# A hybrid decoder layer: the recurrent stage in 64x64 tiles, and the mixing of the attention outputs placed between its products

## The chip, the cores and the metric

The kernel runs on one core of a Trainium2 chip. The metric is the device time of one execution in microseconds. The engines are TensorE (PE; its weight loads are shown apart, as PEld), VectorE (DVE), ScalarE (ACT), GpSimd (POOL) and SyncE (SP), whose queue issues nearly all loads. They run on their own and wait for each other by semaphores.

## What is computed

One layer on 256 tokens of width 1024, batch 1, all in fp32:

```
h = rms_norm(x); z = h @ w_in                       # all branches and gates in one projection
A: RWKV-7, 8 heads of 64: per token  S = S*w + (S a) b' + v k',  y = S r    (scan over 256 tokens)
B: dilated attention, 3 groups (window, dilation) of 4 heads of 64, merged over the groups
C: cross-attention, 4 heads of 128, into 256 memory tokens
mixed = g0*(yA @ p_rwkv) + g1*(yB @ p_dil) + g2*(yC @ p_mem)      # g = sigmoid of z's 3072 gate columns
x = x + mixed @ w_out
x = x + MoE(rms_norm(x))                            # 32 experts, top 4, 1024 -> 2048 -> 1024
```

The scan over tokens is done in chunks of 64: with A (the decayed -kk), B, K and R of a chunk, (I - AB')^-1 is built up by squaring a strictly triangular 64x64 matrix N six times (levels), X collecting the product of the I + N^(2^n). From X come W and Z, so that a chunk is U = W S + Z, and S moves on by B'U + K'V.

## The kernel before

Each engine has an order written out by hand; there is no scheduler. The parts are, in order: the projections; norms; the attention; the turning of the RWKV inputs into token rows; four rounds; the chunk chain; the outputs; the tail (group norm and mixing); the output projection and the routing; the experts.

*Chunks of weights.* `mixer_sync` loads 43 chunks of 1 MB into a ring of six slots; chunk n waits until chunk n-6 is used (`wait_used`). Behind them `early_loads` issues the first eight of the experts' 192 loads of 2 MB (32 experts, six chunks each), five into memory that the recurrent stage has left, three into the ring. From then on each load waits for a slot that an expert has used.

*Gates.* The 12 chunks of the gate projection are cut into 48 quarters of four matmuls of 256 columns (`gate`, L919), and a table, GATE_PLACES, puts them between other products of PE, where PE would wait for ACT and DVE. They accumulate in bank 0. The places are the norms (6 quarters), the attention's units (20), the levels (24, two behind the first level of a round) and the chain (4).

*Attention.* 16 units (kind, head, half of the tokens), first eight of the memory kind, then eight dilated ones. In each PE makes the scores of the next unit (L932 or L938), turns the probabilities (L951), multiplies with the values (L962 or L967); between these DVE takes the maximum and ACT the exponential.

*Rounds.* The eight units of the recurrent stage are pairs of heads (q = 0, 1) by halves of the tokens (two chunks, d = 0, 1); a round has two of them, e = 0, 1. A 64x64 matrix of each chunk stands on the diagonal of a 128x128 one, and the rest is zero by the masks. PE forms the grams (L1001 to L1005; the head's 64 rows as row half of the array, and a wait for the other half between, `row_tile_done`), then six levels: Q and N are squared (L1023, L1024) and X is multiplied (L1026). After each level ACT copies Q and N back (L800) and DVE adds to X (L606). Then come the value products (L1035), Z, W and Y0 (L1045 to L1047), each with a copy by DVE.

*Chain.* For each of four chunks: U from the state (L1058, four matmuls of each row half with a wait between), a gate quarter, the state's update (L1069, L1070), and DVE between them. Then the outputs (L1077, L1084).

*Tail.* The mean over a head by a matmul with ones (L1092), mix(0), the variance (L1119), ACT's root, five operations of DVE, and the other five `mix` (L1111): each makes four blocks of 256 tokens by 128 columns of one product with p_mem, p_dil or p_rwkv, and `mix_out` multiplies with the gates and adds into hT. Then follows the output projection (L1133).

## Time and profile before

| | us |
|---|---|
| median of three runs | 1498.09 |
| the runs | 1489.59, 1498.09, 1499.89 |
| the profiled execution | 1489.42 |
| its span | 1487.4 |
| first expert product starts at | 553.13 |

The profiled execution is near the fastest run; its own time is 2.0 us more than its span. The mean granted clock of TensorE over the span is 0.982 of full speed. Times in the rows are from the start of the span. A row of the timeline merges neighbouring instructions of one line: its start, the time it takes in all, the engine, line and operation, out<-in, their shapes and count, and in brackets how long the engine stood idle before it and what ended that. fp32 matmuls have two records each. In the shapes, 64*64 are the rows and columns of the array in use.

### The profile page before, as it was taken

The numbers are of one execution on the slowest core, as the hardware profiler recorded it, in microseconds if no ns is written. First come the engines' busy times: TensorE is split into PE (matmuls) and PEld (weight loads), VectorE is DVE, ScalarE is ACT, GpSimd is POOL, SyncE is SP. The second block draws the span as 40 slices with busy tenths as digits, with TensorE's granted clock in tenths as the row PEclk, the third lists the DMA queues.
The fourth block names the chain that finished last, engine by engine and source line by source line (L and its number), as shares of the span: only waits on it lengthen the run. The fifth ranks groups of instructions, "written<-read, shape, count | busy, mean of one in ns | idle before, by whom it ended". The sixth has DMA issues, their size and how long they took to land.

```text
span 1487.4 us, 19711 instructions
## 1 busy us (share of the span) xinstructions
PE 1365.2 (92%) x8186; PEld 762.6 (51%) x8186; DVE 367.2 (25%) x814; ACT 313.9 (21%) x491; POOL 15.7 (1%) x51
## 2 busy tenths in 40 slices
PE   6999989999989989989989999999998999999897
PEld 5887867788877763333333333334333333333332
DVE  3336855222223441121111112112112111111111
ACT  2131122411111021131122122122113112211221
POOL 3000000000000000000000000000000000000000
PEclk9999999999899979999999999999999999999999
DMA  8534321110112848999999999999999999999995
GB/s 283 169 118 142 113 85 58 57 58 29 34 52 66 345 166 319 425 428 428 427 427 427 430 427 428 428 428 429 428 428 428 428 427 429 429 428 427 428 428 252
DMA packets 71192, 453.17 MB, mean 305 GB/s; under 512 B 4121, under 2 KB 43117, under 8 KB 46573
## 3 DMA queue, kind: packets, MB, share of 16 engines
q1 hardware_dynamic: 70384, 450.90, 74.0%
q0 software_dynamic: 704, 1.61, 0.3%
q8 instruction: 35, 0.57, 0.2%
q14 instruction: 9, 0.07, 0.0%
q10 hardware_dynamic: 60, 0.01, 0.0%
HBM read 451.46 MB, written 1.05 MB: 304 GB/s over the span
## 4 chain that ended last, share of the span: by engine, by line
PE 80%; DMA 9%; DVE 4%; issue 4%; ACT 3%; ACTq 0%; DVEq 0%; SPq 0%
PE banks L1566 24%; PE banks L1579 14%; PE banks L860 8%; PE banks L919 6%; DMA arena<-w 4%; DMA shared_arena<-w 4%; PE banks L1556 4%; PE banks L1537 3%; PE banks L1589 2%; PE banks L858 2%; PE banks L1133 2%; PE banks L1111 2%; ACT arena L1457 1%; PE banks L1026 1%; PE banks L1023 1%
## 5 line engine op out<-in xcount | busy, mean ns | idle before, releaser
L1566 PE MATMUL banks<-shared_arena 128*64 128x512 f32 x1280 | 294.8, 609 | 3.1 <-DMA shared_arena<-w 2.4
L1382 DVE TENSOR_TENSOR arena<-banks,shared_arena 128x512 f32<-128x512 f32 x64 | 44.0, 687 | 739.1 <-PE banks L1589 739.1
L1566 PEld LDWEIGHTS banks<-shared_arena 128*64 128x64 f32 x1280 | 90.2, 137 | 197.5 <-issue 189.0
L1566 PE MATMUL banks<-arena,shared_arena 128*64 128x512 f32 x768 | 171.6, 595 | 3.0 <-DMA arena<-w 3.0
L1579 PE MATMUL banks<-shared_arena 128*64 128x512 f32 x640 | 146.2, 597 | 16.7 <-DVE arena L1356 11.1
L1457 ACT ACT_TABLE_LOAD x32 | 41.1, 1283 | 481.2 <-PE banks L1566 481.2
L1566 PEld LDWEIGHTS banks<-arena,shared_arena 128*64 128x64 f32 x768 | 53.3, 137 | 116.9 <-issue 109.2
L860 PE MATMUL banks<-arena 128*128 128x256 f32 x480 | 107.8, 387 | 0.8 <-DVE arena L442 0.8
L860 PEld LDWEIGHTS banks<-arena 128*128 128x128 f32 x480 | 93.4, 195 | 16.2 <-issue 1.9
L919 PE MATMUL banks<-arena 128*128 128x256 f32 x384 | 95.2, 396 | 1.6 <-DVE shared_arena L618 0.8
L1579 PE MATMUL banks<-arena,shared_arena 128*64 128x512 f32 x384 | 87.7, 598 | 5.2 <-DVE arena L1356 5.2
L1579 PEld LDWEIGHTS banks<-shared_arena 128*64 128x64 f32 x640 | 46.0, 136 | 86.4 <-issue 74.3
L1589 PE MATMUL banks<-arena 128*128 128x128 f32 x256 | 42.3, 308 | 40.3 <-ACT arena L1457 40.3
L919 PEld LDWEIGHTS banks<-arena 128*128 128x128 f32 x384 | 72.6, 197 | 13.1 <-issue 2.8
L1589 PEld LDWEIGHTS banks<-arena 128*128 128x128 f32 x256 | 35.7, 209 | 69.5 <-ACT arena L1457 66.6
L1556 PE MATMUL banks<-shared_arena 64*128 64x512 f32 x256 | 63.6, 614 | 1.0 <-ACT shared_arena L1472 1.0
L1537 PE MATMUL banks<-shared_arena 128*128 128x64 bf16 x1584 | 54.1, 193 | 1.1 <-DVE shared_arena L1312 1.1
L1537 PEld LDWEIGHTS banks<-shared_arena 128*128 128x128 bf16 x1584 | 53.4, 98 | 1.6 <-DVE shared_arena L1312 1.2
L1579 PEld LDWEIGHTS banks<-arena,shared_arena 128*64 128x64 f32 x384 | 27.1, 136 | 48.1 <-issue 42.4
L800 ACT ACTIVATE shared_arena<-banks 128x512 f32<-128x512 f32 x40 | 23.9, 597 | 101.7 <-PE banks L1024 53.8
L1556 PEld LDWEIGHTS banks<-shared_arena 64*128 64x128 f32 x256 | 22.0, 185 | 42.4 <-issue 42.4
L1462 ACT ACT_TABLE_LOAD x32 | 41.1, 1283 | 0.6
(327 smaller groups left out, 1280.1 us busy)
## 6 DMA issues: line engine op xcount, KB each, us to landing
shared_arena<-w SPq DMA_DIRECT2D x120, 2048.0 KB, 24.9
arena<-w SPq DMA_DIRECT2D x72, 2048.0 KB, 25.3
arena<-w_in SPq DMA_DIRECT2D x30, 1024.0 KB, 5.2
arena<-w_mem_kv SPq DMA_DIRECT2D x4, 1024.0 KB, 4.9
arena<-w_out SPq DMA_DIRECT2D x4, 1024.0 KB, 5.0
arena<-p_mem SPq DMA_DIRECT2D x2, 1024.0 KB, 5.0
arena<-p_rwkv SPq DMA_DIRECT2D x2, 1024.0 KB, 5.0
arena<-x SPq DMA_DIRECT2D x1, 1024.0 KB, 4.9
```

What stands on the lines that cost most here:

```text
L858: ins = mm(o, src[:, k, q * P:(q + 1) * P], w[:, k, :], start=(k == 0), stop=(k == KD - 1))
L860: ins = mm(o, w[:, k, q * P:(q + 1) * P], src[:, k, :], start=(k == 0), stop=(k == KD - 1))
L919: ins = mm(bank(0)[:, q * SEQ:(q + 1) * SEQ], w[:, k, q * P:(q + 1) * P], hT[:, k], start=(k == 0), stop=(k == KD - 1))
L1111: ins = mm(o, w[:, k, (wm + mt) * P:(wm + mt + 1) * P], yt[:, k], start=(k == 0), stop=(k == kn - 1))
L1382: tt(cut(g.hb.rearrange("p a n -> p (a n)"), k=8), cut(bank(TURN_BANK[h]), k=8), bias.unsqueeze(2).broadcast_to([P, 8, CAP]), ALU.add).the ...
L1457: nc.scalar.activation(g.hsb[:, h], bank(H_BANK[h]), ACT.Copy, scale=slot_root) \
L1462: nc.scalar.activation(g.hs, g.hg, ACT.Silu, scale=SWIGLU_ALPHA).then_inc(sem("silu_set"), 1)
L1537: ins = mm(bank(GATHER_BANK)[:, k * CAP:(k + 1) * CAP], src[:, i, k * P:(k + 1) * P], g.sel[:, i, :], start=(n == 0 and i == 0), stop=(n = ...
L1556: mm(bank(2 * i + h), g.selT[r, i * P:(i + 1) * P], g.ye[r, :], start=False, stop=True, skip_group_check=True)
L1566: ins = mm(bank(H_BANK[h])[CAP * gr:CAP * gr + CAP, :], g.x_cols[:, k, :], w[:, k % 2, h, gr], start=(k == 0), stop=(k == KD - 1))
L1579: ins = mm(bank(Y_BANK)[CAP * gr:CAP * gr + CAP, :], act_of, w[:, kk, 512 * gr:512 * gr + 512], start=(c == W1C and kk == 0), stop=(c == C ...
L1589: ins = tr(bank(TURN_BANK[h])[:, at:at + P], g.hsb[:, h, 2 * t + two::4], ident)
```

## The change

*Compact matrices.* Q, N, X and the others are no longer 128x128 with zeros, but hold the two chunks' 64x64 matrices in rows 0 to 63 and 64 to 127 of 64 columns. Every product of the rounds is cut into 64x64 tiles of the array: rows d to columns d (diagonal tiles) in the levels and value products, rows q to columns d in the grams, rows d to columns q for W and Y0. The evacuations have half the columns, and masks of 64 columns are copied once (tile_s and others). The grams have no wait between row halves. DVE copies the value products of both units first, and then Z, W and Y0 of both.

*Gate places.* Norms 8; one in each memory unit and one in each dilated unit; in rounds 0 to 2 one behind the grams, one behind each of five levels, one behind the value products (`inner`); in round 3 one behind the grams and the first two levels; none in the chain.

*Halves.* The mixing with p_mem and p_dil becomes eight halves of two blocks of 128 columns (HALVES), in bank 1: halves 0 and 1 (memory) in round 3, behind level 4 and the value products; 2 and 3 (memory) and 4 and 5 (dilated) in the four chunks of the chain; 6 and 7 (dilated) behind the outputs. A memory half has eight matmuls of 256 columns, a dilated one four. The tail keeps the two mixes with p_rwkv. The outputs use U and mrb by row half d, with a wait after each.

PE at a level of a round, before (L919 is a gate quarter):

```order
L919 MATMUL banks<-arena 128x256 x4
L1023 MATMUL banks<-shared_arena 128x128
L1024 MATMUL banks<-shared_arena 128x128
L1026 MATMUL banks<-shared_arena 128x128
L1023 MATMUL banks<-shared_arena 128x128
L1024 MATMUL banks<-shared_arena 128x128
L1026 MATMUL banks<-shared_arena 128x128
...
L919 MATMUL banks<-arena 128x256 x4
```

and changed (L950 is the gate, L1072 the squares, L1075 the product with X):

```order
L950 MATMUL banks<-arena 128x256 x4
L1072 MATMUL banks<-shared_arena 64x64 x4
L1075 MATMUL banks<-shared_arena 64x64 x2
L1072 MATMUL banks<-shared_arena 64x64 x4
L1075 MATMUL banks<-shared_arena 64x64 x2
L1072 MATMUL banks<-shared_arena 64x64 x4
L1075 MATMUL banks<-shared_arena 64x64 x2
L1072 MATMUL banks<-shared_arena 64x64 x4
L1075 MATMUL banks<-shared_arena 64x64 x2
L950 MATMUL banks<-arena 128x256 x4
```

Each square and each product with X is now two of 64x64, one for each row half; the gate keeps its place.

PE from the last level of a round to the next round's first, before:

```order
L919 MATMUL banks<-arena 128x256 x4
L1026 MATMUL banks<-shared_arena 128x128 x4
L1035 MATMUL banks<-shared_arena 128x64 x4
L1045 MATMUL banks<-shared_arena 128x64
L1046 MATMUL banks<-shared_arena 64x128
L1047 MATMUL banks<-shared_arena 64x128
L1045 MATMUL banks<-shared_arena 128x64
L1046 MATMUL banks<-shared_arena 64x128
L1047 MATMUL banks<-shared_arena 64x128
L1045 MATMUL banks<-shared_arena 128x64
L1046 MATMUL banks<-shared_arena 64x128
L1047 MATMUL banks<-shared_arena 64x128
L1045 MATMUL banks<-shared_arena 128x64
L1046 MATMUL banks<-shared_arena 64x128
L1047 MATMUL banks<-shared_arena 64x128
L1001 MATMUL banks<-shared_arena 128x128
```

and changed (L1086 value products, L1098, L1104, L1105 Z, W and Y0, L1053 grams, L1072 level 0):

```order
L950 MATMUL banks<-arena 128x256 x4
L1075 MATMUL banks<-shared_arena 64x64 x8
L1086 MATMUL banks<-shared_arena 64x64 x8
L950 MATMUL banks<-arena 128x256 x4
L1098 MATMUL banks<-shared_arena 64x64 x4
L1104 MATMUL banks<-shared_arena 64x64
L1105 MATMUL banks<-shared_arena 64x64
L1104 MATMUL banks<-shared_arena 64x64
L1105 MATMUL banks<-shared_arena 64x64
...
L1098 MATMUL banks<-shared_arena 64x64 x4
...
L1105 MATMUL banks<-shared_arena 64x64
L1053 MATMUL banks<-shared_arena 64x64 x40
L950 MATMUL banks<-arena 128x256 x4
L1072 MATMUL banks<-shared_arena 64x64 x16
```

A gate now stands between the value products and Z, and another behind the grams.

PE in the second chunk of the chain, before (L919 is a gate quarter), and changed (L1116 is U, L1037 a half, L1127 and L1128 the state's update):

```order
L1070 MATMUL banks<-shared_arena 64x64
L1058 MATMUL banks<-shared_arena 64x64 x8
L919 MATMUL banks<-arena 128x256 x4
L1069 MATMUL banks<-shared_arena 64x64
```

```order
L1128 MATMUL banks<-shared_arena 64x64
L1116 MATMUL banks<-shared_arena 64x64 x8
L1037 MATMUL banks<-shared_arena,arena 128x256 x8
L1127 MATMUL banks<-shared_arena 64x64
```

The half has eight matmuls where the quarter had four.

PE from the outputs to the output projection, before (L1111 is mix) and changed (L1037 halves 6 and 7, L1153 mean, L1168 variance, L1163 mix, L1184 projection):

```order
L1084 MATMUL banks<-shared_arena 64x64 x16
L1077 MATMUL banks<-shared_arena 64x128 x8
L1084 MATMUL banks<-shared_arena 64x64 x16
L1092 MATMUL banks<-shared_arena 128x512 x2
L1111 MATMUL banks<-shared_arena,arena 128x256 x16
L1119 MATMUL banks<-shared_arena 128x512 x2
L1111 MATMUL banks<-shared_arena,arena 128x256 x64
L1133 MATMUL banks<-arena 128x256 x32
```

```order
L1144 MATMUL banks<-shared_arena 64x64 x16
L1037 MATMUL banks<-shared_arena,arena 128x256 x8
L1153 MATMUL banks<-shared_arena 128x512 x2
L1168 MATMUL banks<-shared_arena 128x512 x2
L1163 MATMUL banks<-shared_arena,arena 128x256 x32
L1184 MATMUL banks<-arena 128x256 x32
```

Forty-eight of the eighty matmuls of `mix` have left this place, eight of them to stand ahead of the mean.

The diff, cut to its core:

```diff
@@ -80,8 +80,14 @@
+HALVES = [(gb, 4 * n + 2 * half, chunk, kn, 2 * half + (0 if gb == 2 else 4 * n))
+          for gb, kn, chunks in ((2, 4, (C_PMEM, C_PMEM + 1)), (1, 2, (C_PDIL, C_PDIL)))
+          for n, chunk in enumerate(chunks) for half in range(2)]
+HALF_PLACES = {("level", 3, 4): (0,), ("inner", 3): (1,), ("chain", 0): (2,), ("chain", 1): (3,), ("chain", 2): (4,),
+               ("chain", 3): (5,), ("outputs", 0): (6, 7)}
...
@@ -112,15 +118,15 @@
-GATE_PLACES = {("norms", 0): 6}
+GATE_PLACES = {("norms", 0): 8}
 for _u, _unit in enumerate(UNITS):
-    GATE_PLACES["attention", _u, 0] = 1 if _u >= 10 else 0
+    GATE_PLACES["attention", _u, 0] = 1 if _unit[0] == "mem" else 0
     GATE_PLACES["attention", _u, 1] = 1 if _unit[0] == "dil" else 0
 for _r in range(4):
+    GATE_PLACES["grams", _r] = 1
     for _lv in range(LEVELS - 1):
-        GATE_PLACES["level", _r, _lv] = 2 if _lv == 0 else 1
-for _c in range(NCH):
-    GATE_PLACES["chain", _c] = 1
+        GATE_PLACES["level", _r, _lv] = 1 if _r < 3 or _lv < 2 else 0
+    GATE_PLACES["inner", _r] = 1 if _r < 3 else 0
...
@@ -358,9 +366,10 @@
+            elif n < C_PRWKV:
+                sp.wait_ge(sem("half_done"), max(m for m in range(8) if HALVES[m][2] == n) + 1)
             elif n < C_OUT:
-                last = max(q for q in range(len(MIX)) if MIX_CHUNKS[q][0] == n)
-                sp.wait_ge(sem("mix_done"), last + 1)
+                sp.wait_ge(sem("mix_done"), n - C_PRWKV + 1)
...
@@ -579,6 +588,31 @@
+        def half_out(place):
+
+            for m in HALF_PLACES.get(place, ()):
+                gb, first, _, _, _ = HALVES[m]
...
+                if gb == 2:
+                    tt(dst, w, gates, ALU.mult).then_inc(sem("half_out"), 1)
+                else:
+                    t = g.kT[:, 2 * (m % 2):2 * (m % 2) + 2]
+                    tt(t, w, gates, ALU.mult).then_inc(sem("half_out"), 1)
+                    dve.wait_ge(sem("half_out"), m + 1)
+                    tt(dst, dst, t, ALU.add).then_inc(sem("half_mixed"), 1)
...
@@ -793,17 +823,18 @@
+                    nc.scalar.activation(g.qxn[:, e].rearrange("p q j n -> p (q j n)"), bank(2 + 3 * e)[:, 0:4 * L],
+                                         ACT.Copy).then_inc(sem("q_updated"), 1)
...
@@ -987,6 +1018,26 @@
+        def half(place):
+
+            for m in HALF_PLACES.get(place, ()):
+                gb, first, n, kn, at = HALVES[m]
...
+                for mt in range(2):
+                    for k in range(kn):
+                        ins = mm(bank(1)[:, mt * SEQ:(mt + 1) * SEQ], w[:, k, (at + mt) * P:(at + mt + 1) * P],
+                                 yt[:, k], start=(k == 0), stop=(k == kn - 1))
...
@@ -1017,34 +1065,44 @@
                     for q in range(2):
-                        Q, N = (g.qxn4[:, e, q, j] for j in range(2))
-                        o = bank(b)[:, q * SEQ:(q + 1) * SEQ]
-                        if lv < LEVELS - 1:
-                            mm(o[:, 0:P], N, Q, start=True, stop=True)
-                            ins = mm(o[:, P:2 * P], Q, N, start=True, stop=True)
+                        for j in range(2 if lv < LEVELS - 1 else 0):
+                            at = (2 * q + j) * L
+                            for rd in rows:
+                                Q, N = (g.qxn[rd, e, q, k] for k in range(2))
+                                ins = mm(bank(b)[rd, at:at + L], (N, Q)[j], (Q, N)[j], start=True, stop=True)
                         if lv:
-                            ins = mm(bank(b + 1)[:, q * P:(q + 1) * P], N, g.xx4[:, e, q], start=True, stop=True)
+                            for rd in rows:
+                                ins = mm(bank(b + 1)[rd, q * L:(q + 1) * L], g.qxn[rd, e, q, 1], g.xx[rd, e, q],
+                                         start=True, stop=True)
```

## Rows read from the trace of the kernel before

**Rows 1.** The profile page, part 1: busy time, share of span, instructions of each engine.
```profile
PE 1365.2 (92%) x8186; PEld 762.6 (51%) x8186; DVE 367.2 (25%) x814; ACT 313.9 (21%) x491; POOL 15.7 (1%) x51
```

**Rows 2.** Windows by stage: busy of each engine, granted clock, DMA share, GB/s.
```profile
281.50:431.00 149.50, 141.36 (x960) 128.39 (x960) 40.92 (x117) 31.08 (x48) 0.00 (x0) 0.95 0.13 43
311.10:347.20 36.10, 33.86 (x242) 30.75 (x242) 10.40 (x30) 6.57 (x11) 0.00 (x0) 1.00 0.10 30
431.80:454.80 23.00, 19.88 (x178) 15.16 (x178) 5.04 (x10) 0.00 (x0) 0.00 (x0) 0.78 0.01 1
600.00:1460.00 860.00, 796.96 (x4982) 311.86 (x4980) 124.40 (x390) 187.35 (x270) 0.00 (x0) 1.00 1.01 428
```

**Rows 3.** Timeline of SyncE's queue, its weight loads.
```profile
502.70 34.21 SPq L1190 DMA_DIRECT2D arena<-w  x3
559.01 26.32 SPq L1197 DMA_DIRECT2D shared_arena<-w  x5
```

**Rows 4.** Timeline at the first expert (start, length, engine, line, wait).
```profile
553.13 3.68 PE L1566 MATMUL banks<-shared_arena 128*64 128x512 f32 x8 [0.69 <-ACT shared_arena L1442]
```

**Rows 5.** Timeline of one level, first round.
```profile
300.39 1.89 PE L919 MATMUL banks<-arena 128*128 128x256 f32 x8
...
302.12 0.39 PE L1023 MATMUL banks<-shared_arena 128*128 128x128 f32 x2
...
304.80 1.89 PE L919 MATMUL banks<-arena 128*128 128x256 f32 x8
```

**Rows 6.** Timeline of the chunk chain, first chunks, small tiles.
```profile
433.74 0.20 PEld L1069 LDWEIGHTS banks<-shared_arena 64*64 64x64 f32 x4 [0.33 <-issue]
...
434.02 0.33 PE L1069 MATMUL banks<-shared_arena 64*64 64x64 f32 x4
...
434.14 0.33 PE L1070 MATMUL banks<-shared_arena 64*64 64x64 f32 x4
...
436.64 0.54 PEld L1058 LDWEIGHTS banks<-shared_arena 64*64 64x64 f32 x8 [0.20 <-PE banks L1058]
437.25 2.39 PEld L919 LDWEIGHTS banks<-arena 128*128 128x128 f32 x8
```

**Rows 7.** Timeline between two units' grams, row halves.
```profile
319.80 0.27 PE L1004 MATMUL banks<-shared_arena 64*128 64x128 f32 x1
...
319.81 0.37 PE L1001 MATMUL banks<-shared_arena 64*128 64x128 f32 x1
```

**Rows 8.** Timeline of PE, memory units of the attention.
```profile
213.15 0.60 PE L932 MATMUL banks<-shared_arena 128*128 128x256 f32 x2
214.08 0.44 PE L951 MATMUL banks<-arena,shared_arena 128*128 128x128 f32 x2 [0.33 <-DVE shared_arena L575]
...
215.54 0.60 PE L932 MATMUL banks<-shared_arena 128*128 128x256 f32 x2
```

**Rows 9.** The chain of waits, dilated units 10 to 12, scores.
```profile
237.40 1.49 PE banks L938 x6
...
250.31 1.49 PE banks L938 x6
```

**Rows 10.** Timeline of the chunk chain, second chunk.
```profile
435.91 1.41 PE L1058 MATMUL banks<-shared_arena 64*64 64x64 f32 x16 [0.98 <-DVE shared_arena L635]
...
440.29 0.30 PEld L1069 LDWEIGHTS banks<-shared_arena 64*64 64x64 f32 x4 [0.65 <-issue]
...
442.94 1.41 PE L1058 MATMUL banks<-shared_arena 64*64 64x64 f32 x16 [0.97 <-DVE shared_arena L635]
```

**Rows 11.** Timeline of the tail.
```profile
461.94 0.69 DVE L642 TENSOR_TENSOR shared_arena<-shared_arena,banks 128x512 f32<-128x512 f32 x1 [2.82 <-PE banks L1084]
...
474.15 1.11 ACT L807 ACTIVATE shared_arena<-banks,arena 128x1024 f32<-128x1024 f32 x1 [17.36 <-PE banks L1119]
...
482.71 1.23 DVE L676 TENSOR_TENSOR shared_arena<-shared_arena 128x1024 f32<-128x1024 f32 x1
...
505.25 15.77 PE L1133 MATMUL banks<-arena 128*128 128x256 f32 x64 [2.58 <-DVE arena L668]
```

More of the change, by code:

```diff
@@ L579, in mixer_vector @@
         attention_out(len(UNITS) - 1)
+        for tile, msk in ((g.tile_s, g.mask_s), (g.tile_l, g.mask_l), (g.tile_i, g.mask_i), (g.tile_one, ident)):
+            for d in range(2):
+                r = slice(d * L, (d + 1) * L)
+                ins = nc.vector.tensor_copy(tile[r, :], msk[r, r])
+        own.link(ins)
+        def half_out(place):
+            for m in HALF_PLACES.get(place, ()):
+                gb, first, _, _, _ = HALVES[m]
+                if m == 0:
+                    dve.wait_ge(sem("gates_out"), C_PMEM - C_GATE)
+                    dve.wait_ge(sem("raw_gates_set"), 1)
+                dve.wait_ge(sem("half_done"), m + 1)
+                dst = hT[:, first:first + 2]
+                w = cut(bank(1), k=2)
+                gates = g.gates[:, 8 * gb + first:8 * gb + first + 2]
+                if gb == 2:
[5 more added lines that the diff above has]
+                    tt(dst, dst, t, ALU.add).then_inc(sem("half_mixed"), 1)
         nc.vector.memset(g.S_hist[:, 0], 0.0)
@@ L629, in mixer_vector @@
                     .then_inc(sem("u_set"), 1)
+            half_out(("chain", c))
             if c == NCH - 1:
@@ L676, in mixer_vector @@
         tt(g.y_rwkv, g.y_rwkv, g.gT, ALU.mult).then_inc(sem("y_rwkv_set"), 1)
-        for q in range(1, len(MIX)):
+        for q in range(len(MIX)):
             mix_out(q)
@@ L795, in mixer_scalar @@
         for r in range(4):
+            gates_out(("grams", r), ACT.Sigmoid)
             for lv in range(LEVELS - 1):
@@ L1062, in mixer_tensor @@
                 ins.then_inc(sem("u_done"), 1)
-            gate(("chain", c))
+            half(("chain", c))
             pe.wait_ge(sem("u_set"), c + 1)
@@ L1074, in mixer_tensor @@
         for i in range(NT):
-            for h in range(RH):
-                q, hp = h % 2, h // 2
-                ins = mm(bank(4 + i)[rows[q], hp * P:(hp + 1) * P], g.U[:, i, h * HD:(h + 1) * HD],
-                         g.mrb[:, 8 * i + h], start=(h < 2), stop=False, skip_group_check=True)
-            row_tile_done(ins)
+            for d, rd in enumerate(rows):
+                for h in range(RH):
+                    q, hp = h % 2, h // 2
+                    at = hp * P + d * L
+                    ins = mm(bank(4 + i)[rows[q], at:at + L], g.U[rd, i, h * HD:(h + 1) * HD],
+                             g.mrb[rd, 8 * i + h], start=(h < 2 and d == 0), stop=False, skip_group_check=True)
+                row_tile_done(ins)
             for h in (0, 2, 4, 6, 1, 3, 5, 7):
@@ L1088, in mixer_tensor @@
             ins.then_inc(sem("y_done"), 1)
+        half(("outputs", 0))
         pe.wait_ge(sem("y_summand"), 1)
```

157 lines of the change are left out of this document (79 added, 78 removed).

## The prediction, made before the changed kernel had run

> **What bounds the kernel now.** I read the page first, then the table by stage, the issues of the weight loads, and last the timeline of TensorE (PE) in the recurrent stage. PE is busy in 92% of the span, which by itself says little [rows 1]. The stages differ: from 600 to 1460 us the DMA share is 1.01 at 428 GB/s; in the four rounds of the recurrent stage it is about 0.1, and PE is busy in 94% of a round [rows 2]. The expert weights come in 32 x 6 = 192 loads of 2 MB. Eight are issued ahead of the experts, the other 184 from 559.01 on, each when a slot has been used [rows 3]. 184 x 2.097 MB / 428 GB/s = 902 us, and 559 + 902 = 1461, where the full DMA share ends. So DMA sets the time of the experts: 934 us from the first up matmul at 553.13 [rows 4] to the end of the span. A microsecond gained ahead of 553 is one at the end, if the eight slots are full by then. They are: the last waits for the fourth output projection, which keeps its place, and is issued by 536.9 [rows 3], 16 us ahead; a load at 428 GB/s takes 4.9.
>
> **What a matmul costs.** An fp32 matmul is two records. A gate quarter (four matmuls of 256 columns) takes 1.73 us (300.39 to 302.12), a level of two units 4.41 (300.39 to 304.80) [rows 5]: the quarter and 12 matmuls of 128x128 at 0.22, with no gap. A 64x64 matmul of 64 columns, always in the same tile of the array, runs at 0.058 us a record (L1058: eight loads in 0.54, the last of them 0.13 long). Where the column half changes (L1069, L1070), four records take 0.115: 0.029 each [rows 6]. Different row halves overlap as well: L1004 and L1001, of two units, start 0.01 apart [rows 7], where each record of such matmuls has 0.11 to itself otherwise. Diagonal tiles, which differ in both, are shown nowhere. Bounds 0.029 and 0.058 a record; I take 0.029, since both ways of overlap are shown singly.
> The Trainium skill ("TensorEngine Tiling (Array Packing)", Performance Considerations) gives every matmul some 60 cycles of overhead and warns against tiling a dimension that is small already. If that were a floor of the whole array, two passes of 60 cycles at 2.4 GHz would be 0.050 us a record (an estimate from that page), and the gain below would come down to nothing. The alternating rows at 0.029 speak against such a floor.
>
> **A round, part by part.** Before: 36.1 us; the four, from the first gram (281.5) to the last state product (431.0), 149.5 at a mean granted clock of 0.95 [rows 2]. That is 5 more than four times 36.1: the clock is at its low level for a while in the last.
> After: 120 level matmuls, 8 for the value products, 24 for state and output, 40 grams: 192, or 384 records, x 0.029 = 11.1. Seven gate quarters x 1.73 = 12.1, one more than before; the fourth round has three and two memory halves of 3.46, as much. Changing from full-width matmuls to 64x64 tiles costs 0.33 (L1069's wait on "issue"), back 0.07 (437.18 to 437.25) [rows 6]: 0.4 x 7 = 2.8. Waits 1.5: the grams for three copies of VectorE (DVE), and levels 3 and 4 of the fourth round, which have no gate as cover. Gone are the wait between the row halves of the grams and PE's wait between two units' products, since both units' value copies now lie under a new gate. The evacuations have half the columns, and each has the other unit's matmuls and a gate as cover (2.4 us); with the gate gone they would be the bound.
> Sum 27.5 a round, 110 for four. I add 5 for a spell of low clock like the fourth round's: 115, **-34**. At 0.058 a record a round is 38.6.
>
> **What is moved.** Attention: two more quarters ahead of the first scores, on the path, +3.5. The eight memory units get one each. A unit has a period of 2.39 (L932 to L932) and waits for DVE and ScalarE (ACT); PE's own sequence with a quarter in it is 0.43 (scores) + 1.73 + 1.46 (L951 to L932) = 3.6 [rows 8]: +1.2 each, +9.8. Six dilated units lose one of their two; a pair takes 12.9 with all four, PE going from piece to piece [rows 9]. -1.73 each at most; I take -1.6, -9.6. Together **+4**, bounds +1 and +8.
> Chunk chain: 23.0 now, at a clock of 0.78 [rows 2]. Four quarters leave it, two memory halves (3.46 each) and two dilated halves (1.73) enter. What is no gate in a chunk is 442.94 - 435.91 - (440.29 - 437.25) = 4.0 [rows 6, 10]. The first chunk has no product with the old state (half of that), and the last no update: 2.2 + 4.0 + 4.0 + 1.3 + 10.4 = 21.9, and 0.7 for what the changes of tiles and a dilated half's two operations on DVE stick out. 22.6 is at full clock; each memory half at half the clock adds up to 3.5. I take **+1**, bounds -2 and +7. The outputs in two row halves have two more waits: **+0.6**.
> Tail: 43.3 now, from the last output (461.94) to the first projection (505.25) [rows 11]. After: half 1.9, DVE 0.7, half 1.9, sums 1.7, three DVE operations 2.8, variance 1.7: 472.7, where ACT now starts at 474.15, as mix(0) stands ahead of it. To the end of DVE's five steps 9.8 (474.15 to 483.94), then 32 mix matmuls x 0.433 = 13.9 in place of 40, and two DVE operations of 1.23: 498.9, -6.3. PE comes out of a wait there, and the projection after such a wait took 15.77 for 64 records of 0.216 (13.9) [rows 11], so +1.9: **-4**. SyncE's queue issues the first five expert loads behind the last dilated half, under this tail; its loads of p_rwkv and w_out wait for chunks that are used earlier than before. GpSimd's bias loads wait for the last mixing product, as before.
>
> **Sum:** 4 - 34 + 1 + 0.6 - 4 = -32.4. The profiled execution took 1489.4; the runs took 1489.6, 1498.1 and 1499.9, median 1498.1. Such a spread is the execution's, so I count from the middle of the two levels, 1493.8: **1461**.
>
> **Rivals.**
> 1. *Diagonal tiles take turns.* In a level they write to one bank from different row halves, and no row shows that: L1069 and L1070 share their rows, L1004 and L1001 write to different banks [rows 6, 7]. Each record 0.058, a round 38.6, four 154 to 159: with the rest +6 to +11, 1500 to 1505. Chance 0.07. The Trainium skill (the same page, Restrictions and Gotchas) says that different row tiles cannot access the same bank simultaneously.
> 2. *PE is fed too slowly.* 0.029 is shown over 32 records; a round has up to 128 without a gate. At 0.045, a value between the bounds, a round is 33.6, the sum -8: 1486. Chance 0.08.
> 3. *A spell of low clock in every round,* as in the fourth now: 15 more, 1476. Chance 0.11.
> 4. *The clock falls and stays down: slower.* In the chain, where small tiles and waits fill half the time, it is 0.78 [rows 2]. At the low level (1.2 GHz) gates and records double and the change of tiles costs 0.65 [rows 10]: 53 a round, four 210, +62 in all, 1556. It decides from some 36% of the rounds' work at that level (36.7 a round). Against it: full-width gates fill half of each level. Chance of slower by over 1%: 0.04.
> 5. *Nothing arrives at the end,* as a slot or a load is late: 1494. Chance 0.02.
> The forecast keeps 0.68. The range runs from -48 (no spell, waits hidden, attention and chain at their lower bounds) to rivals 2 and 3: **1446 to 1487**. A measurement of this kernel tells about 1% from no change: faster 0.80, within 1% 0.14, slower 0.06.
>
> **What would show it.** Level rows of four records in 0.115, a level's period 3.5, rounds of 27 to 28, memory units at 3.6, the first up matmul near 521 and 934 us behind it, a granted clock near 1.0 in the rounds. A period of 4.9 is rival 1; small matmuls slower than 0.115 at full clock, the more the longer their run, are rival 2; gates of 3.46 are rivals 3 and 4. If the first up comes early and the end does not, my reading of the experts is wrong.

## The result, and the profile after

The changed kernel takes 1438.45 us (median of four runs, 1436.58 to 1439.8), the kernel before 1498.99 beside it (four runs, 1489.59 to 1500.41): a ratio of 0.9634, 95% interval 0.9600 to 0.9669. That is 60 us less, where the forecast was 37 less than the median then known (1498.09 to 1461); the measured time lies below the range of 1446 to 1487. The profiled execution took 1438.93 us, with a span of 1436.9 and a mean granted clock of 0.985; the profiled one of before took 1489.42. So 50.5 us of the 60 can be followed from trace to trace, and 10 are between before's profiled execution and its usual runs.

The end moved with the start of the experts, as [rows 3, 4] were read. Timeline at the first up product and of SyncE's queue, after:

```profile
502.64 1.12 PE L1617 MATMUL banks<-shared_arena 128*64 128x512 f32 x2 [0.69 <-ACT shared_arena L1493]
...
453.62 32.54 SPq L1241 DMA_DIRECT2D arena<-w  x3
508.25 26.26 SPq L1248 DMA_DIRECT2D shared_arena<-w  x5
```

553.13 became 502.64 (-50.5), and 934.3 us lie behind it in both kernels. The first eight slots are issued by 486.2, 16 us ahead, as before.

Windows by stage, after (the columns as in [rows 2]: busy time and records of PE, PEld, DVE, ACT, POOL, granted clock, DMA share, GB/s): the four rounds, one round, the chain, the tail, and projection with routing.

```profile
285.75:383.40 97.65, 96.59 (x1760) 81.31 (x1760) 29.04 (x117) 22.88 (x48) 0.00 (x0) 1.00 0.20 67
312.00:336.72 24.72, 24.37 (x441) 20.35 (x441) 7.24 (x31) 5.03 (x12) 0.00 (x0) 1.00 0.26 87
384.50:408.00 23.50, 20.16 (x192) 16.41 (x192) 7.72 (x14) 0.00 (x0) 0.00 (x0) 0.93 0.25 82
...
415.30:456.20 40.90, 25.25 (x89) 18.06 (x89) 17.69 (x18) 6.22 (x6) 0.00 (x0) 0.83 0.72 291
456.20:502.60 46.40, 41.26 (x246) 36.88 (x246) 20.94 (x57) 9.06 (x28) 1.53 (x3) 0.86 0.38 137
```

| stage | before | after | moved | forecast |
|---|---|---|---|---|
| ahead of the first gram | 281.5 | 285.75 | +4.2 | +4 |
| four rounds | 149.5 | 97.7 | -51.8 | -34 |
| chain, with the step into it | 23.8 | 24.6 | +0.8 | +1 |
| outputs | 7.1 | 7.3 | +0.2 | +0.6 |
| tail | 43.3 | 40.9 | -2.4 | -4 |
| projection and routing | 47.9 | 46.4 | -1.5 | 0 |

The rounds are 17 to 18 off. The last two rows are each some 1.5 off, in opposite directions; the others are within a microsecond. Here is a level of the second round in the timeline of TensorE (start, length, engine, line; L950 is a gate quarter, L1072 squares, L1075 products with X):

```profile
314.79 1.99 PE L950 MATMUL banks<-arena 128*128 128x256 f32 x8
316.72 0.45 PE L1072 MATMUL banks<-shared_arena 64*64 64x64 f32 x8
317.00 0.28 PE L1075 MATMUL banks<-shared_arena 64*64 64x64 f32 x4
317.11 0.40 PE L1072 MATMUL banks<-shared_arena 64*64 64x64 f32 x8
317.35 0.28 PE L1075 MATMUL banks<-shared_arena 64*64 64x64 f32 x4
...
318.26 1.99 PE L950 MATMUL banks<-arena 128*128 128x256 f32 x8
```

From 314.79 to 318.26 is 3.47 (forecast 3.5). Eight records of L1072 and four of L1075 take 317.35 - 317.00 = 0.35: 0.029 each, or four in 0.116, as forecast. The grams of the same round stand apart:

```profile
310.45 1.41 PE L1053 MATMUL banks<-shared_arena 64*64 64x64 f32 x80 [0.35 <-DVE shared_arena L655]
311.79 0.48 PE L950 MATMUL banks<-arena 128*128 128x256 f32 x1
```

A record alone is 0.22 long, so 80 records start within 1.41 - 0.22 = 1.19: 0.015 each, half of the forecast. The memory units of the attention have a period of 3.57 (218.50 - 214.93; forecast 3.6):

```profile
214.93 0.60 PE L963 MATMUL banks<-shared_arena 128*128 128x256 f32 x2
...
218.50 0.60 PE L963 MATMUL banks<-shared_arena 128*128 128x256 f32 x2
```

### The profile page after: what moved, and what is told of

It is laid out like the page before. It is cut to its first block, busy times and chain, and to the rows that moved or that the text cites. A ratio compares the mean times of both kernels' runs of the same rounds, so it can differ in the third digit from the quotient of the medians.

```text
span 1436.9 us, 21327 instructions
## 1 busy us (share of the span) xinstructions
PE 1311.5 (91%) x8986; PEld 709.1 (49%) x8986; DVE 357.2 (25%) x828; ACT 305.1 (21%) x491; POOL 15.9 (1%) x51
## 4 chain that ended last, share of the span: by engine, by line
PE 80%; DMA 10%; issue 4%; ACT 3%; DVE 3%; ACTq 0%; DVEq 0%; SPq 0%
PE banks L1617 25%; PE banks L1630 14%; PE banks L891 8%; PE banks L950 6%; DMA arena<-w 5%; DMA shared_arena<-w 5%; PE banks L1607 4%; PE banks L1588 3%; PE banks L1640 3%; PE banks L889 2%; PE banks L1184 2%; PE banks L1037 2%; PE banks L1072 1%; ACT arena L1508 1%; PE banks L1163 1%
## 5 line engine op out<-in xcount | busy, mean ns | idle before, releaser
L1630 PE MATMUL banks<-shared_arena 128*64 128x512 f32 x640 | 146.2, 597 | 16.7 <-DVE arena L1407 11.1
L950 PE MATMUL banks<-arena 128*128 128x256 f32 x384 | 92.5, 386 | 0.8 <-ACT shared_arena L793 0.8
L950 PEld LDWEIGHTS banks<-arena 128*128 128x128 f32 x384 | 70.1, 190 | 11.7 <-issue 1.9
L1523 ACT ACTIVATE shared_arena<-banks 128x512 f32<-128x512 f32 x32 | 19.1, 597 | 102.7 <-PE banks L1630 102.7
```

What stands on the lines that cost most here:

```text
L950: ins = mm(bank(0)[:, q * SEQ:(q + 1) * SEQ], w[:, k, q * P:(q + 1) * P], hT[:, k], start=(k == 0), stop=(k == KD - 1))
L1630: ins = mm(bank(Y_BANK)[CAP * gr:CAP * gr + CAP, :], act_of, w[:, kk, 512 * gr:512 * gr + 512], start=(c == W1C and kk == 0), stop=(c == C ...
```

## The experiments

The versions ran in four sets, each beside runs of the kernel before, and times are compared within one set where that can be. The kernel before had medians of 1494.72 (13 runs), 1490.45, 1499.31 and 1489.90 (seven each) in them, and 1484.96 to 1501.57 over all of them.

### The kernel before again: where a longer execution loses its time

No edit.

> The kernel before, profiled once more, to see what lies between its runs of 1489.6 and those of 1498 to 1500. Theory A (the low clock spell of round 3 is a matter of chance, and the slow level has more such spells): the four rounds take 144 to 160 us, different from the 149.5 of the first profile, while the experts take 934 us from the first up matmul to the end again. Theory B (the two levels lie in the DMA of the experts): the first up matmul is at 553 +-2 again and the experts take up to 944.

This execution took 1499.7 us, 10.3 more than the profiled one of before. Its windows: the four rounds, the second round, and 14 us within that.

```profile
281.40:437.00 155.60, 147.55 (x961) 134.07 (x962) 41.94 (x121) 31.06 (x48) 0.00 (x0) 0.91 0.12 41
310.90:347.10 36.20, 34.80 (x207) 31.48 (x206) 9.56 (x28) 5.37 (x9) 0.00 (x0) 0.81 0.09 30
317.00:331.00 14.00, 13.58 (x61) 12.14 (x62) 5.04 (x15) 0.60 (x1) 0.00 (x0) 0.51 0.01 2
```

The clock was at its lower level (1.2 GHz) for 13.7 us twice in the rounds, from 317 on and again from 358. The rounds took 155.6 in place of 149.5 [rows 2], and the first up product came at 562.2 in place of 553.1, with 935 behind it. So most of the 10 us are low clock, 6 of them in the rounds: theory A. Ahead of the first gram this execution had a spell of 17.1 us at the low level in the attention, from 207.5 on, and the profiled one of before had none there; but it came to the attention 3.7 us earlier (the last norm's product at 189.76 for 193.42), so that both reach the first gram at the same time.

### The tiles alone

All 64x64 tiles and compact matrices, but gate places, mixing and chain as before.

```diff
-HALF_PLACES = {("level", 3, 4): (0,), ("inner", 3): (1,), ...}
-    GATE_PLACES["grams", _r] = 1
+    GATE_PLACES["grams", _r] = 0
-        GATE_PLACES["level", _r, _lv] = 1 if _r < 3 or _lv < 2 else 0
-    GATE_PLACES["inner", _r] = 1 if _r < 3 else 0
+        GATE_PLACES["level", _r, _lv] = 2 if _lv == 0 else 1
+for _c in range(NCH):
+    GATE_PLACES["chain", _c] = 1
```

> The changed kernel's tiles and compact matrices, with the gate places, the six mixes in the tail and the chain of the kernel before. Theory A (the tiles give nearly all): a round of 25 to 26 us instead of 36.1, the four 101 to 103 instead of 149.5, nothing else moves: first up matmul at 505 to 508, time 45 to 50 us under the kernel before, ratio 0.967 to 0.970. Theory B (a good part comes from the places, since the tiles alone bare DVE's and ACT's copies): a round of 30 or more, first up matmul at 525 or later, ratio 0.98 or more.

Measured: 1441.03 us (1438.38 to 1443.63), ratio 0.9643 (0.9585 to 0.9701). The tiles are worth nearly the whole gain: theory A, with a round a little shorter than its 25 to 26. The four rounds, and one of them:

```profile
282.90:381.30 98.40, 90.38 (x1728) 76.27 (x1728) 28.06 (x116) 22.40 (x48) 0.00 (x0) 1.00 0.18 58
317.50:342.20 24.70, 22.61 (x434) 19.08 (x433) 7.24 (x30) 4.44 (x12) 0.00 (x0) 1.00 0.24 85
```

The period is 24.7 with six gate quarters, where the changed kernel has 24.72 with seven. PE was busy for 22.61 here and 24.37 there: the seventh quarter fills waits of 1.8 us. It costs nothing in its new place, but a round doesn't get shorter by it either. The quarter was worth something only where it came from. The smaller evacuations came together with the tiles, and no run takes the two apart.

### The places alone

The 128x128 matrices of before, with the gate places, the halves and the order of DVE's copies of the changed kernel.

```diff
+    GATE_PLACES["grams", _r] = 1
-        GATE_PLACES["level", _r, _lv] = 2 if _lv == 0 else 1
+        GATE_PLACES["level", _r, _lv] = 1 if _r < 3 or _lv < 2 else 0
+    GATE_PLACES["inner", _r] = 1 if _r < 3 else 0
-            gate(("chain", c))
+            half(("chain", c))
```

> The kernel before with its 128x128 matrices, but with the changed gate places, the halves of the mixing, and the value copies of both units first. Theory A (places are worth little by themselves): rounds 0 to 2 at 35 to 36 us (one gate quarter more, two waits of DVE less), attention +4, tail -2: 0 to 8 us under the kernel before, ratio 0.995 to 1.0. Theory B (places are worth 15 us or more, as they keep the clock up): ratio 0.99 or less, and no stretch of low clock in the rounds.

Measured: 1482.1 us (ten runs, 1472.56 to 1486.68), ratio 0.9914 (0.9884 to 0.9944): -13, between the two theories. The four rounds, from the first gram to the last product, and one of them:

```profile
283.24:423.70 140.46, 140.00 (x992) 128.37 (x992) 42.46 (x119) 31.50 (x48) 0.00 (x0) 1.00 0.15 51
312.50:347.60 35.10, 34.99 (x251) 32.08 (x249) 10.48 (x31) 7.17 (x12) 0.00 (x0) 1.00 0.18 61
```

PE is busy for all of a round but 0.1 us, and the clock stays at 1.00 through the four, 9.0 us shorter than in [rows 2]. Some 4 us of that is the period (35.1 for 36.1), as theory A had it, and some 5 the spell of low clock, as theory B had it. In the rounds the two parts of the change don't add up: -51.1 for the tiles and -9.0 for the places, -51.8 together. Both take away waits and, it seems (there is one trace of each), the same low clock; behind the tiles there is little left for the places to win.

### The levels by row half

All products of a level on row half 0 first, then all on row half 1, so that diagonal tiles follow each other only at the switch.

```diff
-                            for rd in rows:
+                for rd in rows:
+                    for q in range(2):
+                        for j in range(2 if lv < LEVELS - 1 else 0):
```

> The changed kernel, but in each level and unit all products of rows 0 to 63 are issued first, then all of rows 64 to 127, instead of alternating. Theory A (matmuls begin in the order of issue, so tiles overlap only when neighbours differ): 0.058 us a record within a run, a level's two units 2.8 us instead of 1.39, a round 31 to 32 instead of 24.7, first up matmul at 526 to 532. Theory B (the second half's products start early out of the queue): 0.029 a record on the whole, rounds of 24.7 to 25.5.

One execution took 1455.27 us, 17 more than the changed kernel, with a period of 28.58 in place of 24.72. A level of it (L1074 is the product with X):

```profile
319.04 1.99 PE L950 MATMUL banks<-arena 128*128 128x256 f32 x8
320.97 0.44 PE L1072 MATMUL banks<-shared_arena 64*64 64x64 f32 x4
321.25 0.28 PE L1074 MATMUL banks<-shared_arena 64*64 64x64 f32 x2
321.37 0.45 PE L1072 MATMUL banks<-shared_arena 64*64 64x64 f32 x6
...
323.16 0.28 PE L1074 MATMUL banks<-shared_arena 64*64 64x64 f32 x2
323.37 1.99 PE L950 MATMUL banks<-arena 128*128 128x256 f32 x8
```

The 48 records of a level now start between 320.97 and 323.22, 0.047 each where they were 0.029. That the products of different row halves run beside each other, in one bank, is thus shown by taking it away; but not to the full 0.058 of theory A, as the next half's first records start among the last of the former (L1072 and L1074 in the rows are mixed at each switch). Both theories missed the number (A had a period of 31 to 32, B of 24.7 to 25.5), and A had the sign.

### The grams over two tiles in place of four

```diff
-                for m, (left, right) in enumerate(...):
-                    for q in range(2):
+                for q in range(2):
+                    for m, (left, right) in enumerate(...):
```

> The grams of a round written one row half after the other, so that four records in turn go to two tiles (two column halves of one row half) in place of four tiles; all else as in the changed kernel. Theory A (four tiles on the array work side by side, two at half that rate): the 80 records of a round's grams take 0.029 each, 2.3 us in place of 1.2; the period of a round is 24.7 + 1.1 = 25.8 us, the time 1438 + 4.5 = 1443. Theory B (the grams were short because DVE's copies came early or because the gates beside them overlap, and the number of tiles has no part in it): the grams stay at 1.2 us, period 24.7, time 1438.

```profile
336.51 2.03 PE L1053 MATMUL banks<-shared_arena 64*64 64x64 f32 x80 [0.35 <-DVE shared_arena L655]
```

2.03 - 0.22 = 1.81 for 80 records, 0.023 each, and a period of 25.34: +0.62 a round, where A said +1.1 and B nothing. With two tiles in turn and overlap only where a unit or row half changes, the rate is between 0.015 and 0.029. So four tiles in turn are what made the grams short, though the size lies between the theories. The whole execution took 1449.15, 10 more than the changed kernel, but only 2.5 of it is in the rounds: the trace has 20.5 us of low clock in the chain and outputs (see the repeat below).

### Thin gates

Leaves part of the gate projections out: one matmul of each quarter in the rounds is issued, in place of four.

```diff
-                for k in range(k0, k0 + KD // 2):
+                thin = place[0] in ("grams", "level", "inner")
+                for k in range(k0, k0 + (1 if thin else KD // 2)):
```

> Leaves part of the gate projections out: of the four matmuls of each gate quarter placed in the grams, levels and inner products of the rounds one is issued. So the rounds consist mostly of 64x64 matmuls, with 0.43 us of full-width matmuls where 1.73 were. Theory A (the granted clock in the rounds holds because the full-width gates fill most of them; small tiles alone let it fall, the slower rival of the prediction): the clock falls to the low level in the rounds, records of small tiles take 0.058 in pairs of tiles, and a period is well above the 24.7 - 7 x 1.30 = 15.6 us that leaving work out would give, 20 or more. Theory B (the clock holds with small tiles as well): full clock in the rounds, and a period of 15.6 to 18 us, the more above 15.6 the more the evacuations of DVE and ScalarE, no longer covered, are waited for. The span from the first gram to the last state product then falls from 97.7 to 65 to 75 us.

Its window of a round, and the second half of level 0 and a later level in its timeline (L951 is the gate):

```profile
297.58:314.46 16.88, 15.57 (x406) 12.44 (x406) 7.24 (x30) 5.04 (x12) 0.00 (x0) 1.00 0.38 127
```

```profile
302.42 0.68 PE L1073 MATMUL banks<-shared_arena 64*64 64x64 f32 x16 [0.64 <-DVE shared_arena L633]
...
309.55 0.70 PE L951 MATMUL banks<-arena 128*128 128x256 f32 x2
310.18 0.45 PE L1073 MATMUL banks<-shared_arena 64*64 64x64 f32 x8
...
311.73 0.70 PE L951 MATMUL banks<-arena 128*128 128x256 f32 x2
```

The clock held at 1.00 through rounds of mostly small tiles, and the period was 16.89: theory B, 1.3 above what leaving work out gives. So the fall of the clock that rival 4 of the prediction feared doesn't come even with most of the full-width work gone, and what was said against it (full-width gates fill half of each level) wasn't needed to hold the clock. In such a level the evacuations need no more cover than the other unit's matmuls and 0.4 us of a gate: its period is 2.18 (3.47 less 1.29), so that at this length they are not yet the bound, as the prediction had it for no gate at all. They are in level 0, where PE now waits 0.31 and 0.64 us for DVE behind the grams: that is 0.95 of the 1.3.

### Four halves in the tail

This and the versions behind it start from the changed kernel.

```diff
-... ("chain", 2): (4,), ("chain", 3): (5,), ("outputs", 0): (6, 7)}
+... ("mean", 0): (4,), ("variance", 0): (5, 6, 7)}
+HALF_BANK = (1, 1, 1, 1, 1, 0, 1, 0)
```

> Of the eight dilated halves (1.73 us each) four move from the chunk chain and the outputs into the tail, where PE waits for DVE and ScalarE: half 4 ahead of the variance, halves 5, 6, 7 behind it. All else as in the changed kernel. Theory A (the halves 4 to 7 lie on the path in chain and outputs, and lie under DVE's and ScalarE's steps in the tail, where they also keep the granted clock up): chain -2, outputs and tail together -4 to -6, the first up matmul near 495 us, and the time 1430 (1427 to 1433), ratio to the kernel before 0.957. Theory B (in the tail the two operations of DVE on each half come into DVE's own chain, which is the bound there, and take back what PE gains): time 1436 to 1440, ratio 0.963.

Measured: 1434.09 us (1433.35 to 1436.67), ratio 0.9616 (0.9562 to 0.9670), between the two theories. The repeat of the changed kernel below has the same 20.5 us of low clock in chain and outputs. Against it, chain and outputs went from 37.0 to 35.0 (theory A's 2), and the tail from 41.6 to 39.6: 4 in all, where A had 6 to 8. Part of the tail's 2 is clock: the spell at the low level there is 6.8 us long for 10.2. The windows of chain with outputs and of the tail, in this version:

```profile
379.60:414.60 35.00, 28.88 (x304) 24.57 (x304) 7.98 (x18) 0.00 (x0) 0.00 (x0) 0.73 0.19 61
414.60:454.20 39.60, 28.99 (x107) 21.88 (x106) 20.28 (x22) 4.94 (x5) 0.00 (x0) 0.85 0.62 254
```

### And the row halves by turns in the chain

```diff
-                for h in (0, 2, 4, 6, 1, 3, 5, 7):
+                for h in range(RH):
-                    ins = mm(bank(2)[cr, h * HD:(h + 1) * HD], ...)
-                    if h == 6:
-                        row_tile_done(ins)
+                    ins = mm(bank(4 + q)[cr, hp * HD:(hp + 1) * HD], ...)
```

> As the version with four dilated halves in the tail, and the chain's products with the old state in two banks, one for each row half, so that they go to the two row halves by turns without a wait between them; the second part of the outputs goes to the row halves by turns as well, in one bank at the same partitions as before. Theory A (row halves by turns overlap as in the levels, and the three waits between row halves in the chain and one in the outputs go): a further -3 to -4 us ahead of the first up matmul, time 1426 to 1427. Theory B (the waits between row halves were hidden under what DVE does, so that they are worth nothing): the same time as the version with the halves alone, within 1 us.

Measured: 1431.03 us (1428.99 to 1432.55), ratio 0.9601 (0.9546 to 0.9655), 3.1 less than the version ahead of it in the same set: the difference of theory A (3 to 4), though the time itself is above its 1426 to 1427. The product with the old state takes 0.68 in place of 1.41 [rows 10]:

```profile
390.12 0.68 PE L1121 MATMUL banks<-shared_arena 64*64 64x64 f32 x16 [0.97 <-DVE shared_arena L677]
```

### Filled waits, and the changed kernel again

20 + 9 + 9 matmuls of 128x128, whose results nobody reads, in three waits of PE.

```diff
+        def fill(o, n):
+            for _ in range(n):
+                mm(o[:, 384:512], ident, ident, start=True, stop=True)
+        fill(bank(2), 20)
         pe.wait_ge(sem("y_rwkv_set"), 1)
         for q in range(len(MIX)):
             mix(q)
+        fill(bank(7), 9)
...
+        g.fill(bank(6), 9)
         pe.wait_ge(sem("chosen_set"), 1)
```

> The version with four halves in the tail and the chain's row halves by turns, and idle waits of PE filled with 128x128 matmuls whose results nobody reads: 20 (4.3 us at full clock) before the mixing of the attention outputs, where PE waits 5.9 us for DVE, 9 (1.9 us) before the output projections, where it waits 2.6, and 9 before the routing's positions, where it waits 2.7. Theory A (PE's waits are what brings the granted clock down in the tail and again before the experts): the spells near 427 and 482 us go or shrink, the 64 mixing records take 14 us in place of 16, the first up matmul comes near 494.5, the expert stage is 2 to 3 us shorter (931 to 932 in place of 930.7 to 934.3 behind the first up), time 1426 to 1428 where the version without the fill took 1431.0. Theory B (the clock falls for the load of the chip before, or on a count of its own, and not for the waits): the spells stay, and at the low level the fill takes twice its time, 8.6 us in a wait of 5.9: time 1431 to 1435.

> The changed kernel a second time, beside the others on the same chip. Theory A (in the kernel before the runs differ by spells of low clock in the rounds and the chain; in the changed kernel the rounds have none, so that only spells in the start, the chain, the tail and before the experts are left): rounds of 24.72 us again, 97.7 in all, and runs within 8 us of each other near 1438, where those of the kernel before lie up to 15 apart; a spell of 10 to 20 us in the chain would add 4 to 7 us to it. Theory B (the low clock comes at any place, by the chip's own doing): spells in the rounds as well, a period above 25 in one or more, and runs as far apart as those of the kernel before.

With the filled waits: 1424.82 us (1422.71 to 1426.87), ratio 0.9507 (0.9468 to 0.9546); the changed kernel beside it 1440.48 (1434.63 to 1444.82), 0.9603 (0.9560 to 0.9646). Groups of TensorE in the tail, without the fill and with it (busy us, mean ns of one | idle time before it):

```profile
L1163 PE MATMUL banks<-shared_arena,arena 128*128 128x256 f32 x64 | 15.5, 407 | 5.9 <-DVE shared_arena L711 5.9
```

```profile
L1163 PE MATMUL banks<-shared_arena,arena 128*128 128x256 f32 x64 | 14.1, 381 | 1.5 <-DVE shared_arena L711 1.5
L1168 PE MATMUL banks<-arena 128*128 128x128 f32 x50 | 5.9, 275 | 0.0
```

The 64 mixing records are back at full clock (14.1), and the spell of low clock at 427 is gone. It is gone in all three traces with these waits filled, and all eight traces without the fill that have only the mixing with p_rwkv behind this wait have one. So in the tail it is the wait that brings the clock down. The Trainium skill says the same ("TensorE: Matmul & The Clock Gate", Part 1): a gate lets the array's clock through at half or full rate by how busy TensorE has been lately. These traces agree, in the tail and, below, in the chain.

Ahead of the experts that isn't shown: the spell there went from 13.7 us to 6.8, with 3.4 more in the first expert, but a second trace of the same version, below, has 13.7 again. The time is 6 us less than that of the version without the fill, from the medians of two sets; between the profiled executions it is 2.3 (1428.99 to 1426.69), and 4.7 to the second one (1424.30), of which 3.7 lie ahead of the attention, where no fill is.

The repeat of the changed kernel: its rounds and chain with outputs.

```profile
285.70:383.50 97.80, 96.25 (x1740) 80.85 (x1732) 29.67 (x121) 22.37 (x48) 0.00 (x0) 1.00 0.21 68
...
383.00:420.00 37.00, 32.37 (x320) 26.99 (x320) 10.68 (x22) 0.00 (x0) 0.00 (x0) 0.77 0.18 58
```

Theory A in the rounds, 24.71 each at a clock of 1.00. In chain and outputs there are 20.5 us of low clock (in the first profile 3.4), which cost 5.4 us more there. The runs lie 10 us apart, where theory A had up to 8 and those of before lay 16; the first four runs of the changed kernel lay 3 apart.

### Filled waits in the chain

```diff
+                fill(bank(7), 3)
                 pe.wait_ge(sem("s_set"), c)
...
+            if c >= 2:
+                fill(bank(7), 2)
             pe.wait_ge(sem("u_set"), c + 1)
...
+        fill(bank(7), 6)
         pe.wait_ge(sem("y_summand"), 1)
```

> The version with the filled waits, and filled waits in the chunk chain too: 3 matmuls of 128x128 that nobody reads (0.65 us) ahead of each chunk's product with the old state, where PE waits 1.1 us, 2 ahead of the state products of chunks 2 and 3, where it waits 0.99 us, and 6 ahead of the mean of the outputs, where it waits 1.6. In the trace of the version with the filled waits a spell of low clock of 17.1 us begins in the chain at 399.4, behind 4.4 us in which PE was busy for less than half. Theory A (waits and small tiles together bring the clock down there): the spell in the chain goes or shrinks to 3.4, the outputs run at full clock, the first projection starts 5 to 7 us earlier in place of 447.7, time 1418 to 1420. Theory B (the fill doesn't hold the clock, and each fill puts a change of tiles of 0.3 us on the path, or twice that at the low level): the spell stays, time 1425 to 1428.

> The version with the filled waits a second time, on the same chip as the one with the filled chain, so that the two are compared directly. Every theory: near 1424.8 us again (1422 to 1427), with a spell of low clock of 10 to 20 us in the chain.

Windows of the chain with outputs, of projection with routing, and of the first expert; with the filled chain, and then without:

```profile
385.00:407.00 22.00, 20.95 (x329) 17.63 (x327) 6.69 (x12) 0.00 (x0) 0.00 (x0) 1.00 0.23 77
442.60:490.20 47.60, 45.09 (x264) 40.86 (x264) 20.92 (x57) 9.05 (x28) 1.52 (x3) 0.85 0.53 195
490.20:520.00 29.80, 27.72 (x162) 11.16 (x164) 6.50 (x26) 5.28 (x8) 0.00 (x0) 0.90 0.72 277
```

```profile
381.20:407.00 25.80, 20.88 (x303) 17.82 (x301) 6.69 (x12) 0.00 (x0) 0.00 (x0) 0.78 0.20 66
444.40:491.80 47.40, 44.88 (x264) 40.65 (x264) 20.98 (x57) 9.06 (x28) 1.52 (x3) 0.86 0.53 194
491.80:521.00 29.20, 27.17 (x172) 11.23 (x174) 6.44 (x26) 5.65 (x8) 0.00 (x0) 1.00 0.75 290
```

Theory A held in the chain and not in the sum. The spell in the chain is gone (clock 1.00 for 0.78), and from the last product of the rounds to the first projection it is 59.4 us in place of 65.0. But the spell ahead of the experts, 13.7 us without the filled chain, was 20.5 with it and ran into the first expert, and the stage of the experts took 933.9 in place of 930.5. And this trace came to the first gram 3.8 us later (285.64 for 281.83), ahead of anything that differs between the two: it has a spell of low clock at 144, which the other has not. These three, -5.6, +3.4 and +3.8, make up nearly all of the 1.9 us between the profiled executions (1426.22 and 1424.30). The time: 1422.93 (1417.20 to 1426.22), ratio 0.9535 (0.9486 to 0.9583), beside 1424.02 (1423.44 to 1425.56), ratio 0.9556 (0.9514 to 0.9598): no difference that these runs can tell. Its four executions had granted clocks of 0.991, 0.991, 0.997 and 0.993 and took 1426.22, 1425.64, 1417.20 and 1420.21: the fastest is the one with almost no low clock. Why the later spell grew in the profiled one is open; one trace of each is no proof that the one caused the other.

The version with the filled waits beats the kernel before in two sets (1424.8 and 1424.0), and the changed one, in the set where both ran, by some 15 us.

## Why the prediction was wrong

*What held.* The reading of the experts: -50.5 at the first up product and 934.3 behind it. Attention: +4.2 for +4, memory units at 3.57 for 3.6. The rate of diagonal tiles, 0.029 a record: rival 1 fell. In each level two row halves write into one bank, at different partitions, and take 0.35 for twelve records. The Trainium skill says that different row tiles can't access the same bank simultaneously ("TensorEngine Tiling (Array Packing)", Restrictions and Gotchas); for tiles at different partitions, as here, these rows say otherwise. The same page gives each matmul some 60 cycles (Performance Considerations), by which two passes would be 0.050 us a record, an estimate; the levels take 0.029 and the grams 0.015. Rival 2 (0.045 in long runs) fell as well: 80 records without a gate were the fastest of all.

*What came out by luck.* Chain and outputs came within 0.4 us, but the repeat of the same kernel took 5.4 more there, by its longer spell of low clock. The tail with the projection moved by -3.9 for -4, but by other parts: the variance took 3.5 for 1.7, at low clock, and the projection behind it got 1.5 shorter, 14.05 for 15.77, which the sum had left as it was. The mixing took 16.0, near the 13.9 and 1.9 of the sum. Timeline of the tail, after:

```profile
424.17 3.53 PE L1168 MATMUL banks<-shared_arena 128*128 128x512 f32 x4 [2.38 <-DVE shared_arena L689]
...
437.56 16.02 PE L1163 MATMUL banks<-shared_arena,arena 128*128 128x256 f32 x64 [9.87 <-DVE shared_arena L706]
...
456.21 14.05 PE L1184 MATMUL banks<-arena 128*128 128x256 f32 x64 [2.62 <-issue]
```

*What failed: the term of the rounds, 115 forecast, 97.7 measured.* The mechanism was the right one, but every part of that term but the gates themselves was set too high. A round is 24.72 for 27.5:
- the records: levels 7.0, value products 0.46, Z, W and Y0 1.03, grams 1.2, together 9.7 for 11.1. The 40 grams go to four tiles in turn, at 0.015 a record, and the 48 records of Z, W and Y0 are at 0.021; 0.029, the rate of two tiles, had been used for all. The experiment with two tiles puts the grams back by 0.62 a round;
- the waits: some 0.5 for 1.5. Of that 0.35 is the wait for the copies ahead of the grams. They are nearly done when PE gets there; that this is due to the value copies under the new gate is not shown, as the version with the tiles alone waits 0.35 there too;
- the changes of tiles: a gate costs 2.07 in all, 0.34 over its 1.73, so 2.4 for 2.8 in seven;
- the four take 97.7, which is 1.2 less than four times 24.72: the fourth is 0.7 shorter, and the rest is at the ends.

That is 12.3 of the 17.3. The other five were "a spell of low clock like the fourth round's": none was in the rounds, in ten traces with small tiles, nor in that with thin gates. It came in both traces of before's rounds, and the one trace of the places alone, which takes away their waits, has none.

*The base.* The sum was made against 1493.8, the middle of before's two levels, as if that spread would stay. The repeat shows what an execution of 1499.7 has more of: low clock, most of it in the rounds, where the change removes it. The changed kernel's first four runs lay at its profiled time. So the gain from run to run is 10 us more than from profile to profile, and the forecast stood 4.4 above what its own sum gives from 1489.4. With the 18 us by which the stages fell short of the time forecast for them (-50.5 for -32.4), that is the whole distance from 1461.

*The range* ended at -48, made of the lower bounds of attention and chain and no spell and no waits; these add up to nearly -50, which would not have reached the measured time either. A rate below 0.029 was not among its bounds: the rows ahead showed each way of overlap by itself, and both together, which four tiles allow, had been taken to give no more than one.

## What to carry to other kernels

When a stage is rebuilt and the rows show two ways of overlap one by one, the lower bound of the new rate is both together, not the better of the two. A spell of low clock in the stage that was replaced went out with it here: count it as a likely gain, allow for spells in the stages behind (20.5 us in the repeat), and ask of the longer executions where in the program they lose their time. And once a stage has no waits, waits elsewhere are worth filling, with real work first (the halves in the tail), and with matmuls that nobody reads where there is none (some 6 us here by the medians of two sets, less from trace to trace).

## What the runs showed of the hardware

- 64x64 fp32 matmuls of 64 columns start, on average, 0.058 us a record apart in one tile [rows 6], 0.029 with two tiles in turn, whether they differ in the columns [rows 6], the rows (0.031 in the chain's product with the old state by turns: (0.68 - 0.22) / 15) or both, and 0.015 with four; 0.047 where the row half changes every 12 records, as the runs of the two halves overlap at their ends.
- Two row halves that write to one bank at different partitions don't wait for each other: in the levels they keep to 0.029 a record.
- Passing from 64x64 tiles to full width and back costs 0.34 us in all (2.07 for a gate quarter of 1.73).
- The granted clock stayed at its full level in rounds of small tiles with 3.0 us of full-width work in 16.9. It fell where PE waits: in the chain, in the first trace with the filled waits, behind 4.4 us in which PE was busy for 2.0. Work that nobody reads in the waits of tail and chain kept it up there.
- With 6 to 8 us of low clock in the first expert the expert stage took 933.9 to 935.4 us, with none 930.4 to 930.8 (four traces), though DMA bounds it: it seems that what the first slots are late is not caught up.
